# A two-block sequence model on one core: the query search of PEER on rows not yet normalised

## The diff under test

The search multiplies `x * gain` in place of the normalised rows. `x_parts` holds its high and low parts, 256 tokens, and two more columns that hold the shift's high and low parts, so the product of each query tile has the shift's product in column 256. When a tile is evacuated, VectorE copies that column to `shift_col` and multiplies the tile by `rstd`; ScalarE then adds the shift column. The parts of `x * gain` are made while `out2` still runs; the sum of squares on TensorE comes behind the first query tile, root and reciprocal behind the rounding of the next two. The 14 matmuls on constants between the two stages are gone. `h_hi` and `h_lo`, which the experts' rows still need, are made between the query tiles. The diff, without the declarations of semaphores:

```diff
--- before.py
+++ after.py
@@ -213,6 +213,9 @@
         probs = [sb(f"probs{t}", [A_HEADS, (t + 1) * P], three) for t in range(TT)]
         pT = [sb(f"pT{t}", [t + 1, A_HEADS, P], three) for t in range(TT)]
         stats = [sb(f"stats{t}", [3, A_HEADS], three) for t in range(TT)]
+    with ExitStack() as search:
+        x_parts = sb("x_parts", [2, DC, T + 2], search, F32R)
+        shift_col = sb("shift_col", [2 * PEER_HEADS], search)
     before_peer.close()
@@ -425,11 +428,11 @@
                     step = add_parts(out, tile_parts(j, c), moving(c), first and c == 0, last and c == DC - 1)
                 step.then_inc(tile_used, 1)
 
-        def product3_part(out, j, c, h_rest):
+        def product3_part(out, j, c, h_rest, moving=h_parts):
             if c % (DC // 2) == 0:
                 nc.tensor.wait_ge(*rest_at(j, c // (DC // 2)))
             nc.tensor.wait_ge(h_rest, c + 1)
-            step = add_parts(out, tile_parts(j, c), h_parts(c), c == 0, c == DC - 1)
+            step = add_parts(out, tile_parts(j, c), moving(c), c == 0, c == DC - 1)
             if c % (DC // 2) == DC // 2 - 1:
                 step.then_inc(tile_used, 1)
@@ -777,7 +780,7 @@
         nc.tensor.wait_ge(norm_root, 4)
         keep_busy(0, 8)
         for c in range(DC):
-            product3_part(banks[0][:, 0:T], base, c, att_h_rest)
+            product3_part(banks[0][:, 0:T], base, c, ada_h_rest)
         for n in range(1, DC):
             if n == 1:
                 nc.tensor.wait_ge(x_copied, DC + 1)
@@ -883,17 +886,19 @@
                 nc.tensor.wait_ge(ada_added, 2 * DC * RING)
             if n < RING:
                 mod_sums(6, (n - 1) * DC, n + 2)
+
+
+        def x_and_shift(c):
+            return x_parts[:, 0, c, :], x_parts[:, 1, c, :]
+
+        base = STREAM["peer_q"]
+        for c in range(DC):
+            product3_part(banks[0][:, 0:T + 2], base, c, peer_x_rest, x_and_shift)
         last_squares(5, 3 * (DC - 2) + RING - 1, (out2_squared, DC), square[:, RING - 1, :])
-
-
-        base = STREAM["peer_q"]
-        keep_busy(7, 14)
-        for c in range(DC):
-            product3_part(banks[0][:, 0:T], base, c, peer_h_rest)
         for n in range(1, 2 * PEER_HEADS):
             if n >= RING:
-                nc.tensor.wait_ge(pq_copied, n - RING + 1)
-            product3(banks[n % RING][:, 0:T], base + n, h_parts)
+                nc.tensor.wait_ge(pq_scaled, n - RING + 1)
+            product3(banks[n % RING][:, 0:T + 2], base + n, x_and_shift)
 
         def expert_tile(n):
             if n >= RING:
@@ -923,6 +928,7 @@
                 step = mm(banks[4 + b][:, chunk(n)], hot2[b][:, n, :], hot1[g % 2][:, n, :], start=True, stop=True)
             step.then_inc(hot_summed, 1)
 
+        nc.tensor.wait_ge(ada_h_rest, 2 * DC)
         nc.tensor.wait_ge(pq_copied, PEER_HEADS + RING + 1)
         expert_tile(0)
         nc.tensor.wait_ge(pq_copied, 2 * PEER_HEADS)
@@ -957,7 +963,7 @@
                skip_group_check=True).then_inc(y_summed, 1)
 
         def spread_gain(n):
-            nc.tensor.wait_ge(mod_ready, 5)
+            nc.tensor.wait_ge(mod_ready, 6)
             for k in range(4):
                 step = mm(banks[n][:, chunk(k)], ones, diagonals[:, 4 * n + k, :], start=True, stop=True)
             step.then_inc(gain_spread, 1)
@@ -1236,10 +1242,10 @@
         root(0)
         for c in range(DC):
             nc.scalar.wait_ge(ada_normed, c + 1)
-            act(h_hi[:, c, :], scratch2[:, c, :], ACT.Identity, scale=1.0, bias=modulation(0, c)).then_inc(att_h_rounded, 1)
-
-
-        nc.scalar.wait_ge(att_h_rest, DC)
+            act(h_hi[:, c, :], scratch2[:, c, :], ACT.Identity, scale=1.0, bias=modulation(0, c)).then_inc(ada_h_rounded, 1)
+
+
+        nc.scalar.wait_ge(ada_h_rest, DC)
         base = STREAM["qk"]
         copy_x(1)
         for n in range(DC):
@@ -1297,29 +1303,51 @@
             nc.scalar.copy(h_hi[:, 2 * pair:2 * pair + 2, :],
                            banks[4 + pair][:, :].rearrange("p (a n) -> p a n", a=2)).then_inc(out2_h_rounded, 1)
         base = STREAM["out2"]
-        for n in range(DC):
-            round_tile(base + n + 1)
-            if n == DC - 1:
-                round_half(base + DC + 1, 0)
-            nc.scalar.wait_ge(out2_added, n + 1)
+
+        def round_x(c):
+            act(x_parts[:, 0, c, 0:T], xT[:, c, :], ACT.Copy, scale=gain[:, c:c + 1]).then_inc(peer_x_rounded, 1)
+
+        def square_x(n):
             if n >= RING:
                 nc.scalar.wait_ge(sumsq_added, 2 * (DC - 2) + RING - 1 + max(1, n - RING))
             act(square[:, n % RING, :], xT[:, n, :], ACT.Square).then_inc(out2_squared, 1)
-        round_half(base + DC + 1, 1)
+
+        for n in range(DC):
+            round_tile(base + n + 1)
+            nc.scalar.wait_ge(out2_added, n + 1)
+            if n < DC - 1:
+                square_x(n)
+            if n == RING + 1:
+                nc.scalar.wait_ge(mod_ready, 5)
+                round_x(0)
+                round_x(1)
+            elif n == RING + 2:
+                for c in range(2, DC - 1):
+                    round_x(c)
+        round_x(DC - 1)
+        square_x(DC - 1)
+
+
+        base = STREAM["peer_q"]
+        round_tile(base + 1)
+        round_tile(base + 2)
         nc.scalar.wait_ge(norm_summed, 6)
         root(5)
-        for c in range(DC):
-            nc.scalar.wait_ge(peer_normed, c + 1)
-            act(h_hi[:, c, :], scratch3[:, c, :], ACT.Identity, scale=1.0, bias=modulation(3, c)).then_inc(peer_h_rounded, 1)
-
-
-        nc.scalar.wait_ge(peer_h_rest, DC)
-        base = STREAM["peer_q"]
+
+        def shift_search(n):
+            nc.scalar.wait_ge(pq_scaled, n + 1)
+            act(pq[:, n, :], pq[:, n, :], ACT.Identity, scale=1.0, bias=shift_col[:, n:n + 1]).then_inc(pq_copied, 1)
+
         for n in range(2 * PEER_HEADS):
+            if n >= 2:
+                round_tile(base + n + 1)
+            if 2 <= n < DC + 2:
+                nc.scalar.wait_ge(ada_normed, DC + n - 1)
+                act(h_hi[:, n - 2, :], scratch3[:, n - 2, :], ACT.Identity, scale=1.0,
+                    bias=modulation(3, n - 2)).then_inc(ada_h_rounded, 1)
             if n:
-                round_tile(base + n + 1)
-            nc.scalar.wait_ge(tile_used, used_at(base + n))
-            nc.scalar.copy(pq[:, n, :], banks[n % RING][:, 0:T]).then_inc(pq_copied, 1)
+                shift_search(n - 1)
+        shift_search(2 * PEER_HEADS - 1)
 
         def copy_scores(t, dst):
             for g in range(4):
@@ -1777,17 +1805,14 @@
                 tt(xT[:, 0, :], xT[:, 0, :], first[:, :], ALU.add).then_inc(first_added, 1)
 
         def adaptive_gain(name, scale):
-            stt(gain[:, :], mod[:, scale * DC:(scale + 1) * DC], 1.0, col(name, 0, DC), ALU.add, ALU.mult).then_inc(vector_chain, 1)
-            nc.vector.wait_ge(vector_chain, chain())
-
-        def adaptive_parts(x, tmp, normed, rounded, rest, shift):
-            for c in range(DC + 1):
-                if c < DC:
-                    stt(tmp[:, c, :], x(c), gain[:, c:c + 1], rstd[:, :], ALU.mult, ALU.mult).then_inc(normed, 1)
-                if c:
-                    nc.vector.wait_ge(rounded, c)
-                    stt(h_lo[:, c - 1, :], tmp[:, c - 1, :], modulation(shift, c - 1), h_hi[:, c - 1, :], ALU.add,
-                        ALU.subtract).then_inc(rest, 1)
+            return stt(gain[:, :], mod[:, scale * DC:(scale + 1) * DC], 1.0, col(name, 0, DC), ALU.add, ALU.mult)
+
+        def adaptive_norm(x, tmp, c):
+            stt(tmp[:, c, :], x, gain[:, c:c + 1], rstd[:, :], ALU.mult, ALU.mult).then_inc(ada_normed, 1)
+
+        def adaptive_rest(tmp, shift, c, rounded):
+            nc.vector.wait_ge(ada_h_rounded, rounded)
+            stt(h_lo[:, c, :], tmp[:, c, :], modulation(shift, c), h_hi[:, c, :], ALU.add, ALU.subtract).then_inc(ada_h_rest, 1)
 
         def read_mods(summed, ready, bank, at, n, count):
             nc.vector.wait_ge(mod_summed, summed)
@@ -1796,11 +1821,16 @@
             nc.vector.wait_ge(mod_ready, ready)
 
         read_mods(1, 1, 0, T, 1, 1)
-        adaptive_gain("norm1", 1)
+        adaptive_gain("norm1", 1).then_inc(vector_chain, 1)
+        nc.vector.wait_ge(vector_chain, chain())
         reciprocal_root(4)
         read_mods(2, 2, 1, T, 0, 1)
         nc.vector.wait_ge(rstd_ready, 4)
-        adaptive_parts(lambda c: banks[c][:, 0:T] if c else xT[:, 0, :], scratch2, ada_normed, att_h_rounded, att_h_rest, 0)
+        for c in range(DC + 1):
+            if c < DC:
+                adaptive_norm(banks[c][:, 0:T] if c else xT[:, 0, :], scratch2, c)
+            if c:
+                adaptive_rest(scratch2, 0, c - 1, c)
 
 
         base = STREAM["qk"]
@@ -1873,25 +1903,49 @@
             tt(h_lo[:, of, :], banks[4 + pair][:, :].rearrange("p (a n) -> p a n", a=2), h_hi[:, of, :],
                ALU.subtract).then_inc(out2_h_rest, 1)
         base = STREAM["out2"]
+
+        def rest_x(c):
```

(48 more changed lines are left out.)

## The computation

```python
x = x + g1 * mixed                                   # residual after the projection
h2 = rmsnorm(x, norm2_g) * (1.0 + sc2) + sh2         # x * rsqrt(mean(x*x) + EPS) * g * (1 + sc2) + sh2
# in peer_ffn(h2):
q = jnp.einsum('cd,de->ce', h2, w_q)                 # 1024 -> 8 heads x 256
s = jnp.einsum('chpk,pnk->chpn', q, sub_keys)        # product keys, top 16 of each half, top 16 of the pairs
act = gelu(jnp.einsum('cd,chkd->chk', h2, expert_u[eid]))
y = jnp.einsum('chk,chkd->cd', gate * act, expert_v[eid])
x = x + g2 * y
```

## Where the time went without the edit

| | |
|---|---|
| time, median of 3 runs | 1376.95 us (1375.56 to 1380.52) |
| the profiled execution's own time | 1376.23 us |
| its span | 1374.9 us |
| TensorE matmul busy | 1345.5 us (98%) |
| VectorE busy | 994.3 us (72%) |
| ScalarE busy | 832.0 us (61%) |
| GpSimd busy | 237.1 us (17%) |
| chain that ended last | TensorE 92%, VectorE 5% |
| granted TensorE clock, mean | 0.997 of full speed |

### Its profile

The page is one execution under the profiler, slowest core; times in us unless marked ns, Lnnn a source line. Parts: engine busy times, 40 slices in busy tenths (PEclk is TensorE's granted clock), DMA queues, the critical chain, the costliest instruction groups (busy, mean ns, idle before and its releaser), DMA issues.

```text
span 1374.9 us, 24270 instructions
## 1 busy us (share of the span) xinstructions
PE 1345.5 (98%) x9040; PEld 1205.9 (88%) x9040; DVE 994.3 (72%) x1993; ACT 832.0 (61%) x1857; POOL 237.1 (17%) x208
## 2 busy tenths in 40 slices
PE   7999989999999999999999999999999999999998
PEld 6666678999999899999999999999988888888886
DVE  6765867887778755599987787888866566566665
ACT  5544456774445634544459889898855555555554
POOL 1001120000010010399982222222100000000000
PEclk9999999999999999999999999999999999999999
DMA  7331146888995434455554444444465555555553
GB/s 264 123 97 57 63 142 210 280 284 277 326 320 190 148 123 158 141 181 172 182 169 142 151 141 151 140 153 147 147 198 175 179 188 191 188 184 187 194 185 123
DMA packets 68598, 243.04 MB, mean 177 GB/s; under 512 B 7733, under 2 KB 8000, under 8 KB 68160
## 3 DMA queue, kind: packets, MB, share of 16 engines
q1 hardware_dynamic: 67248, 235.44, 51.9%
q0 software_dynamic: 944, 5.75, 1.2%
q10 hardware_dynamic: 288, 0.30, 0.1%
HBM read 240.40 MB, written 1.05 MB: 176 GB/s over the span
## 4 chain that ended last, share of the span: by engine, by line
PE 92%; DVE 5%; ACT 1%; issue 1%; DMA 1%; SPq 0%; POOL 0%; ACTq 0%; DVEq 0%
PE bank L409 27%; PE bank L411 26%; PE bank L410 26%; PE bank L923 4%; PE bank L531 1%; DVE w_lo L1407 1%; PE bank L537 1%; PE bank L511 1%; DMA ring<-in_tiles 1%; DVE rstd L1416 1%; PE bank L911 1%; PE bank L496 1%; PE bank L755 0%; PE bank L711 0%; DVE h_lo L1789 0%
## 5 line engine op out<-in xcount | busy, mean ns | idle before, releaser
L1407 DVE TENSOR_TENSOR w_lo<-ring,w_hi 128x512 fp32r<-128x512 f32 x694 | 484.3, 737 | 176.9 <-ACT w_hi L1001 163.9
L409 PE MATMUL bank<-h_hi,w_hi 128*128 128x256 f32 x1760 | 512.9, 291 | 6.4 <-DVE h_lo L1789 2.7
L410 PE MATMUL bank<-h_lo,w_hi 128*128 128x256 f32 x1760 | 498.6, 283 | 0.0
L411 PE MATMUL bank<-h_hi,w_lo 128*128 128x256 f32 x1760 | 498.1, 283 | 0.0
L1001 ACT CAST w_hi<-ring 128x512 fp32r<-128x512 f32 x790 | 451.3, 616 | 52.7 <-PE bank L411 46.9
L409 PEld LDWEIGHTS bank<-h_hi,w_hi 128*128 128x128 f32 x1760 | 337.4, 192 | 19.4 <-issue 12.8
L410 PEld LDWEIGHTS bank<-h_lo,w_hi 128*128 128x128 f32 x1760 | 338.1, 192 | 1.4 <-issue 1.2
L411 PEld LDWEIGHTS bank<-h_hi,w_lo 128*128 128x128 f32 x1760 | 337.8, 192 | 0.0
L409 PE MATMUL bank<-w_hi,g_hi 128*128 128x512 f32 x512 | 202.5, 396 | 0.1
L410 PE MATMUL bank<-w_lo,g_hi 128*128 128x512 f32 x512 | 201.9, 394 | 0.0
L411 PE MATMUL bank<-w_hi,g_lo 128*128 128x512 f32 x512 | 201.8, 394 | 0.0
(11 more groups left out here) (331 smaller groups left out, 1524.5 us busy)
## 6 DMA issues: line engine op xcount, KB each, us to landing
ring<-in_tiles SPq DMA_DIRECT2D x140, 512.0 KB, 3.7
ring<-in_experts_u SPq DMA_DIRECT2D x128, 512.0 KB, 3.4
ring<-in_experts_v SPq DMA_DIRECT2D x128, 512.0 KB, 3.5
ada_w<-in_w_ada SPq DMA_DIRECT2D x64, 384.0 KB, 4.5
att<-in_att POOLq DMA_DIRECT2D x1, 2304.0 KB, 10.0
const<-in_const POOLq DMA_DIRECT2D x1, 1280.0 KB, 7.8
xT<-in_x SPq DMA_DIRECT2D x2, 512.0 KB, 6.0
const<-in_const POOLq DMA_DIRECT2D x2, 512.0 KB, 5.8
```

What stands on the lines that cost most here:

```text
L409: mm(out, weight[0], moving[0], start=start, stop=False, skip_group_check=skip)
L410: mm(out, weight[0], moving[1], start=False, stop=False, skip_group_check=skip)
L411: return mm(out, weight[1], moving[0], start=False, stop=stop, skip_group_check=skip)
L1407: tt(w_lo[:, j % 2, half(n)], ring[:, j % RING, half(n)], w_hi[:, j % 2, half(n)], ALU.subtract).then_inc(rest_by_vector, 1)
```

## Timing with the edit

Run time stayed within half a per cent, down by 0.36%.

| | before | changed |
|---|---|---|
| time, median of 14 runs each | 1376.91 us (1374.61 to 1380.52) | 1371.69 us (1370.71 to 1373.69) |
| ratio, 95% interval | | 0.9964 (0.9955 to 0.9973) |
| the profiled execution's own time | 1376.23 us | 1370.76 us |
| its span | 1374.9 us | 1369.4 us |

The changed kernel is 5.2 us faster by the medians, 0.38%; the interval of the ratio puts the gain between 3.7 and 6.2 us. It is real and stays within the half per cent that was called most likely.

A forecast was written before the change was run, and what follows sets the result against it. The prediction took TensorE as the bound on both sides of a chain of small steps. Its terms, 4.1 - 0.8 - 0.35, gave a net gain of 3 us and 1374.0 us, range 1371.0 to 1377.3.

The forecast's parts named there:

- the half per cent that was called most likely: Whole kernel: a time within 0.5% of before, given 0.90; faster by over 0.5% 0.06, slower by over 0.5% 0.04.
- the stage is bound by TensorE on both sides: Projection to search: TensorE bounds both sides, small steps between; busy 49.95 of 50 us behind, so savings reach the end.
- The second search tile starts 4.1 us sooner: Start of the search: second tile at about 516.8 us, where it was 520.83; claimed as 4.1 us earlier.
- Rounding five chunks ahead of the first search tile's weights delays them: ScalarE before the search: five casts at about 0.45 us precede 1.2 us of weights' rounding; weights ready near 511.3.
- Root and reciprocal leave the chain: Between projection and search: the change takes root and reciprocal, 1.8 us, out of the chain of small steps.
- A stall of 0.8 us at the fourth tile, behind the reciprocal: Search, fourth tile: the reciprocal sits ahead of that tile's rest on VectorE; an expected stall of 0.8 us.
- Two more columns cost 0.35 us: Search matmuls on TensorE: two more columns in 256 over some 46 us of matmuls cost 0.35 us.
- VectorE has room in the steady state: Search tiles: VectorE needs about 2.9 us by means, 2.75 expected with overlap, against TensorE's 2.9; no stall.
- the rival, in which VectorE is the limit at 0.4 us a tile: Search: eight tiles each 0.4 us longer, gain of 3 becomes 0.5 us slower, 1377.5 us; no separate chance given.

## Looking back

### Why the prediction was right, and where its terms were off

The main cause of the gain is that TensorE no longer waits for the norm, nor for chunks scaled by it, before it starts the search. From the projection's last residual row to the second search tile the kernel before takes 11.56 us and the changed one 3.41. Of these 8.15 us it gives 4.24 back, as that last row comes 30.24 us behind the projection's first residual row in place of 26.00. The net is a second search tile 3.91 us sooner.

The wait itself was tested. When the changed kernel was made to wait for the reciprocal again, with TensorE kept busy by filler matmuls on constants so that its clock stayed at full level, it took 1376.83 us, ratio 0.9999 to the kernel before. The stretch from the projection's first residual row to the first matmul on the keys went from 79.15 us (filler, no wait) to 83.62 us. Before it was 83.63, and the change as it stands has 79.80. In that kernel the norm was ready 4.6 us later than before, and from there to the second search tile it took 4.5 us less, as the chunks were already made. So the test sizes the wait in the changed order; it does not show that the early chunks and the new order do nothing by themselves.

- *That the stage is bound by TensorE on both sides, and what is saved between them reaches the end.* Right. Behind the stretch the profiles take 808.03 us before and 807.77 after, so its 3.83 us are kept.
- *The second search tile starts 4.1 us sooner.* It started 3.91 us sooner, counted from the first residual row (33.65 us behind it, 37.56 before); the prediction's own two times, 520.83 and 516.8, give 4.0. That it came so near is in part luck, as two misses cancel. The last chunk was ready 0.5 us sooner than counted (31.79 us behind the first residual row, 32.33 counted), but from there to the second tile it took 1.9 us and not 1.2. The clock had fallen to half, which the count did not have; with filler in the idle time that last part took 1.2 us, and the second tile came 0.66 us sooner (32.99 us behind the first residual row).
- *Rounding five chunks ahead of the first search tile's weights delays them.* Right, and the count had it nearly as long as it was: weights ready 28.0 us behind the first residual row, 28.7 measured. What the count doesn't say is that this order is a loss that could be avoided. TensorE idled 2.28 us for the weights' rest. With those weights rounded first the stretch fell by 2.53 us, or 1.88 against the kernel with the clock held by filler. With no part made ahead at all and filler in the idle time it fell to 77.15 us, 2.00 less than with the same filler and the parts ahead. So the change could have brought 83.63 - 77.15 = 6.5 us and brought 3.8: the order lost 2.0 of it and the fall of the clock 0.65.
- *Root and reciprocal leave the chain.* Right, and they are only part: in the kernel before, with the norm's factor left out and root and reciprocal moved behind the chunks, the stretch shrank by 1.82 us and the time by 1.6. The rest is the chunks' own chain. Before, VectorE made two passes a chunk in turn with ScalarE's one, 0.79 us a chunk; in the kernel with no part made ahead, one pass of VectorE runs beside one of ScalarE, 0.40 us a chunk. In the change as it stands only the last of the eight chunks is still rounded behind the last residual row.
- *A stall of 0.8 us at the fourth tile, behind the reciprocal.* This step failed: there was none. VectorE's reciprocal ran from 516.34 to 518.09 us, and the fourth tile's rest from 519.72 to 521.01, ahead of TensorE's need for it near 521.4. TensorE is busy 50.00 of the 50 us from 520 on. The prediction gives no times for this step, so what it had wrong in it stays open. VectorE's timeline:

```profile
516.34 1.75 DVE L1444 RECIPROCAL rstd<-rstd 128x256 f32<-128x256 f32 x1
...
519.72 1.29 DVE L1435 TENSOR_TENSOR w_lo<-ring,w_hi 128x512 fp32r<-128x512 f32 x2
```

- *Two more columns cost 0.35 us.* Too much: from the second search tile to the first matmul on the keys it is 46.07 us before and 46.15 after, 0.08 more for everything in it.
- *VectorE has room in the steady state, 2.75 us a tile against TensorE's 2.9.* Right that it has room, and 2.75 was too much: VectorE is busy 2.5 of the 2.88 us and waits 0.38 to 0.40 us for TensorE in each tile with all its passes. So the rival, in which VectorE is the limit at 0.4 us a tile, did not come true; its own sum (eight tiles at 0.4 us against a gain of 3) gives 0.2 us slower and not 0.5. VectorE's timeline:

```profile
527.32 0.16 DVE L1941 COPY shift_col<-bank 128x1 f32<-128x1 f32 x1 [0.39 <-PE bank L414]
527.40 0.41 DVE L1942 TENSOR_TENSOR acts<-bank,rstd 128x256 f32<-128x256 f32 x1
527.73 0.47 DVE L1811 SCALAR_TENSOR_TENSOR scratch<-xT,gain,rstd 128x256 f32<-128x256 f32 x1
528.12 1.28 DVE L1435 TENSOR_TENSOR w_lo<-ring,w_hi 128x512 fp32r<-128x512 f32 x2
529.33 0.48 DVE L1815 SCALAR_TENSOR_TENSOR h_lo<-scratch,mod,h_hi 128x256 fp32r<-128x256 f32 x1
```

- *What was not foreseen.* TensorE idled between its stages where 14 filler matmuls had stood, and in the profile its clock was at half from 511.3 to 514.7 us. With 9 filler matmuls put back the stretch was 0.65 us shorter and the clock stayed full.

The sum of the prediction was 3 us where the stage shows 3.8: the stall that did not come (0.8 us) and the columns (0.27 less than counted) outweigh the 0.2 by which the second tile came short of its 4.1. The time forecast was 1374.0 us and the measured one is 1371.69, near the low end of the range. The medians differ by 5.2 us, with an interval from 3.7 to 6.2, which holds 3.8. Where the last 1.4 us lie is not settled: the profiles put 1.47 us ahead of the stage, where the programs are the same and the clock fell once more in the kernel before. The first residual row came between 481.7 and 484.6 us in eight profiles of eight kernels with the same program up to there, with no order by kernel (483.27 and 483.22 in the two with the old stage, 481.71 to 484.55 in the six others). It goes with the clock: in the five profiles with a granted share of 0.83 from 160 to 170 us that row came at 482.77 us or later, and in the three with 1.00 there at 481.71, 481.80 and 482.64. So it is taken for scatter and not for the change. That is argued from single profiles, not shown.

### What to carry to other kernels

A factor that is the same for a whole row commutes with the product. Where a norm's sum, root and reciprocal keep TensorE waiting, multiply first and scale at evacuation. Count as the gain the chain between the last input and the second tile (11.56 us became 3.41 here), and take off what the new order puts ahead of that last input (4.24).

Work made ahead is only free on an engine that nothing urgent waits for. Here five casts made early stood in front of the weights that TensorE needed next, and cost 1.9 us of the stretch (79.15 against 77.27 us, with the clock at full level in both).

Before idle time is opened on TensorE by removing filler, look at the granted clock behind it. In an experiment that adds a wait, hold the clock, or two causes are measured as one. And when such an experiment lands on the time of before, look at whether the thing waited for comes as early as it did: here it came 4.6 us later.

### What the runs showed of the hardware

TensorE's clock was granted at two levels only in these profiles, 1.00 and 0.50 of full speed (2.4 and 1.2 GHz), with shares between them where a window spans a change. The Trainium skill, TensorE: Matmul & The Clock Gate, "What's actually happening", says that the clock gate passes either 4 or 8 of every 8 pulses. The traces here agree: a matmul of 258 columns starts 0.12 us after the one before at full level and 0.21 to 0.22 at half.

In the changed kernel the clock fell behind an idle time of only 2.3 us (507.7 to 510.0), and it fell when TensorE was at work again, at about 511.3. When TensorE idled for 5.1 us and, after one sum, for another 2.35 us, the clock was at half from 512 to 522 us, and that cost 2.45 us of the stretch from the first residual row to the keys (86.07 against 83.62 with filler in the same idle times). With an idle time of 0.41 us ahead of the first search tile, or with filler, it didn't fall in this stage.

The same program had its clock fall at different places from one profile to the next ahead of the stage: near 161 us in the kernel before, at full level there in the changed one. Over eight kernels with the same program up to there, the granted share from 160 to 170 us was 0.83 in five profiles and 1.00 in three. The Trainium skill, TensorE: Matmul & The Clock Gate, "What's actually happening", says of the rise of the clock that its point varies from run to run of the same kernel. The traces here show the like for its fall. A difference of 1 to 2 us between two single profiles can be that alone.
